# Attention in units of up to three pairs of key blocks over six score banks, one bank for the values' sum, division from PSUM

**Profiler page.** How to read it: one execution, slowest core, us unless ns; L and a number is a source line. 1 busy time by engine, 2 the same in 40 slices (tenths; PEclk the granted TensorE clock), 3 DMA queues, 4 the chain that set the end, 5 groups by cost and what they waited for, 6 DMA issues and landing times.

```text
span 4509.8 us, 59244 instructions; the slowest of 8 cores (4501.4 to 4509.8 us)
## 1 busy us (share of the span) xinstructions
PE 4387.1 (97%) x21022; PEld 1883.1 (42%) x21448; DVE 2842.3 (63%) x3808; ACT 2304.0 (51%) x3064; POOL 90.4 (2%) x172
## 2 busy tenths in 40 slices
PE   6999999999999999999999999999999999999998
PEld 2344444444444444434444444444444444443333
DVE  5646566566766776776646465766657666766661
ACT  5453637355374474565435354453744636536632
POOL 1010100000000000000000000000000000000000
PEclk9999999999999999999999999999999999999999
DMA  9778776564533422422444443434234233232233
GB/s 182 180 133 197 146 177 139 140 176 122 167 98 118 161 89 86 145 81 80 171 149 167 140 162 122 166 113 161 85 119 154 94 121 116 89 126 80 85 108 135
DMA packets 144577, 594.85 MB, mean 132 GB/s; under 512 B 16416, under 2 KB 16416, under 8 KB 138400
## 3 DMA queue, kind: packets, MB, share of 16 engines
q1 hardware_dynamic: 120096, 504.71, 32.4%
q0 software_dynamic: 24192, 86.32, 11.9%
HBM read 615.42 MB, written 61.87 MB: 150 GB/s over the span
## 4 chain that ended last, share of the span: by engine, by line
PE 87%; DVE 6%; ACT 3%; issue 2%; DMA 1%; POOL 0%; DVEq 0%; SPq 0%; ACTq 0%; POOLq 0%
PE ps L539 20%; PE ps L524 19%; PE ps L592 10%; PE ps L570 9%; PE ps L460 7%; PE ps L577 6%; PE ps L496 5%; PE ps L406 4%; PE ps L508 3%; DVE h L1011 2%; DVE wsum L1082 2%; PE ps L472 1%; ACT PT L810 1%; DVE pooled L1086 1%; PE ps L483 1%
## 5 line engine op out<-in xcount | busy, mean ns | idle before, releaser
L810 ACT ACTIVATE PT<-ps 128x1024 bf16<-128x1024 f32 (+3 forms) x1152 | 1033.0, 948 | 753.8 <-PE ps L577 741.1
L1177 DVE TENSOR_TENSOR es<-es,PT 128x1024 f32<-128x1024 f32 (+3 forms) x1024 | 1151.8, 1125 | 112.0 <-ACT PT L810 87.2
L539 PE MATMUL ps<-fT,ring 128*128 128x512 bf16 x4004 | 924.8, 380 | 15.8 <-ACT rs L795 6.7
L524 PE MATMUL ps<-h,ring 128*128 128x512 bf16 x3956 | 918.2, 380 | 14.6 <-issue 4.7
L539 PEld LDWEIGHTS ps<-fT,ring 128*128 128x128 bf16 x4096 | 378.4, 98 | 531.9 <-issue 113.7
L524 PEld LDWEIGHTS ps<-h,ring 128*128 128x128 bf16 x4064 | 373.8, 98 | 533.3 <-issue 124.5
L570 PE MATMUL ps<-qabs,ckvn 128*128 128x512 bf16 (+3 forms) x2256 | 547.5, 361 | 8.4 <-ACT PT L810 4.4
L592 PE MATMUL ps<-PT,ckvtok 128*128 128x512 bf16 (+2 forms) x2252 | 547.1, 362 | 6.1 <-ACT oraw L819 2.3
L1209 DVE TENSOR_TENSOR fT<-rb 128x512 bf16<-128x512 f32 x256 | 177.3, 692 | 591.2 <-ACT rb L830 591.0
L759 ACT ACTIVATE sq<-xb 128x1024 bf16<-128x1024 f32 x192 | 201.7, 1052 | 579.3 <-DVE xb L1215 326.7
L508 PE MATMUL ps<-h,ring 128*128 128x512 bf16 x2009 | 447.6, 380 | 4.8 <-DMA ring<-wst 2.1
(11 more groups left out here) (104 smaller groups left out, 2907.1 us busy)
## 6 DMA issues: line engine op xcount, KB each, us to landing
ring<-wsc SPq DMA_DIRECT2D x708, 512.0 KB, 3.4
ring<-wst POOLq DMA_DIRECT2D x156, 512.0 KB, 6.4
xb<-x SPq DMA_DIRECT2D x31, 2048.0 KB, 10.1
out<-xb SPq DMA_DIRECT2D x15, 2048.0 KB, 10.0
wsc<-ring SPq DMA_DIRECT2D x48, 512.0 KB, 6.3
posi<-pos SPq DMA_DIRECT2D x16, 256.0 KB, 4.3
wsc<-stg SPq DMA_DIRECT2D x6, 512.0 KB, 5.2
xb<-x SPq DMA_DIRECT2D x4, 512.0 KB, 9.1
```

The lines of the kernel that those rows point to most:

```text
L524: m = e.matmul(out=bank(b), lhsT=sl[:, 8 * (k % 2) + kc, :], rhs=h2[:, kc, :], start=(kc == 0), stop=(kc == 7))
L539: m = e.matmul(out=bank(b), lhsT=sl[:, 8 * (r % 2) + kc, :], rhs=fT[:, 8 * r + kc, :], start=(r == 0 and kc == 0), stop=(r == 3 and kc == 7))
L810: act.at(e.activation(out=PT[u % NPT][:, :, off:512], in_=ps[:, 2 * x:2 * x + 2, off:512], func=AF.Exp, scale=SCALE), "s_pe", n.of("s_pe", ...
L1177: dve.at(e.tensor_tensor(out=es[:, :, off:512], in0=es[:, :, off:512], in1=P[:, :, off:512], op=ALU.add), "es_dve", n.of("es_dve", before) ...
```

**Old kernel.**

- time, median of 3 runs: 4642.62 us
- the three runs: 4511.11, 4642.62, 4857.63 us
- span of the profiled execution (slowest core; all eight 4501.4 to 4509.8 us): 4509.8 us
- TensorE matmuls busy: 4387.1 us, 97%
- TensorE weight loads busy: 1883.1 us, 42%
- VectorE busy: 2842.3 us, 63%
- ScalarE busy: 2304.0 us, 51%
- mean granted TensorE clock of the cores: 0.993 to 0.995
- chain that ended last, TensorE's share: 87%

**Task.**

```python
def block(i):                                  # one block of 128 queries, 8 heads, S = 4096
    qn, qr = q_nope[:, start:start+128], q_rope[:, start:start+128]
    sc = (einsum('bqhd,bkhd->bhqk', qn, k_nope)
          + einsum('bqhd,bkd->bhqk', qr, k_rope)).astype(float32) * scale
    p = softmax(where(k_idx <= q_idx, sc, -inf)).astype(v.dtype)
    return einsum('bhqk,bkhd->bqhd', p, v)
...
x = x + (gate_a * a + gate_b * bm) @ w_out     # a: pooling mixer, bm: attention
hm = rmsnorm(x, g_mlp)
x = x + square(relu(hm @ w_mlp_in)) @ w_mlp_out
return rmsnorm(x, g_final)
```

**Modification.**

- For chunks 2 to 7 of a sequence a unit (a batch) is up to three pairs of score tiles over six banks (0 to 5); bank 6 takes the values' sum and bank 7 an MLP output group; other MLP groups and the row sums borrow the two banks of the unit's first pair after their exponentials. Chunks 0 and 1 keep units of up to two pairs, two banks for the values' sums (6, 7) and two others (4, 5).
- The heads go one by one: a pair is two key blocks of one head (in one place per two heads, a block of each), and the two narrowest diagonal blocks share a bank. A second copy of the rotated query with its halves swapped (`qx`, two DMAs per chunk) serves the 64-row matmuls.
- The copies of the values' sum to SBUF (`raw_output`) are gone; the division reads PSUM, head by head, and the next head's first value matmul on that bank waits for it (`o_dve`).
- The values of a unit come after the scores and the first half of the MLP share of the next unit; in the first attention the norm of chunk 1 moves behind the heads.

```diff
+    qx = sb("qx", [128, 4, T], BF16)
...
-    esb = sb("esb", [128, 2, T], BF16)
-    oraw = sb("oraw", [128, 2, T], F32)
+    esb = [sb("esb%d" % i, [128, T], BF16) for i in range(2)]
...
+    def span(c, kb):
+        if kb == 4 * c + 3:
+            return 128, 256, 384
+        off = offset(c, kb)
+        return off, 512, off
+    def batches_of(c):
+        out = []
+        for g in range(4):
+            a, b = 2 * g, 2 * g + 1
+            if c == 0:
+                out += [[((a, (0,)), (b, (0,))), ((a, (1,)), (b, (1,)))], [((a, (2, 3)), (b, (2, 3)))]]
+                continue
+            first = [((a, (kb,)), (a, (kb + 1,))) for kb in range(0, 4 * c, 2)]
+            first += [((a, (4 * c + 1,)), (a, (4 * c + 2, 4 * c + 3))), ((a, (4 * c,)), (b, (0,)))]
+            second = [((b, (kb,)), (b, (kb + 1,))) for kb in range(1, 4 * c, 2)]
+            second += [((b, (4 * c + 1,)), (b, (4 * c + 2, 4 * c + 3)))]
+            for part in (first, second):
+                m = -(-len(part) // (3 if c > 1 else 2))
+                out += [part[len(part) * r // m:len(part) * (r + 1) // m] for r in range(m)]
+        return out
...
+            tiles = late + [(pair[x][0], q, x, pair[x][1]) for q, pair in numbered[-1] for x in range(2)]
+            late = []
+            if c > 0 and tiles[-1][0] != tiles[-2][0]:
+                late = [tiles.pop()]
+            stages.append(sorted(tiles, key=lambda t: t[0]))
...
+    def shares(ci, u):
+        nb = nbatches(ci)
+        if u == 0:
+            return range(HEAD), range(0)
+        total = GROUPS - HEAD - TAIL
+        g0, g1 = HEAD + total * (u - 1) // (nb - 1), HEAD + total * u // (nb - 1)
+        half = g0 + (g1 - g0 + 1) // 2
+        for k in range(max(g0 + 1, 33), g1):
+            if k % 4 == 0:
+                half = k
+        return range(g0, half), range(half, g1 + (TAIL if u == nb - 1 else 0))
...
+    def pbank(ci, h):
+        return 6 if ci % nch > 1 else 6 + h % 2
+    def place(i):
+        wide = i % nch > 1
+        pairs = [(0, 1), (2, 3), (4, 5)][:3 if wide else 2]
+        others = [7] if wide else [4, 5]
+        held = None
+        for u in range(nbatches(i)):
+            taken = [pairs.pop(0) for part in batch(i, u)]
+            for (q, pair), b in zip(batch(i, u), taken):
+                SBANK[i, q] = b
+            pairs += taken[1:] + taken[:1]
+            spare = [b for b in others if b != held] + list(taken[0])
+            for half in range(2):
+                if half == 1 and u > 0:
+                    for h in ended(i, u - 1):
+                        DBANK[i, h] = spare[0]
+                        spare = spare[1:] + spare[:1]
...
+                for k in shares(i, u)[half]:
+                    if k < 32:
+                        GBANK[i, k] = spare[0]
+                        spare = spare[1:] + spare[:1]
+                        continue
+                    if k % 4 == 0:
+                        held = others[(k - 32) // 4 % len(others)]
+                        spare = [b for b in spare if b != held]
+                    GBANK[i, k] = held
+                    if k % 4 == 3:
+                        spare.append(held)
+                        held = None
...
+        def scores(i, u):
             c = i % nch
+            for q, pair in batch(i, u):
+                for x, (h, kbs) in enumerate(pair):
+                    b = SBANK[i, q][x]
+                    last = claim(b, "exp_act", (i, q))
+                    for kb in kbs:
+                        lo, hi, q0 = span(c, kb)
+                        m = e.matmul(out=ps[:, b, lo:hi], lhsT=ckvn[:, 128 * kb:128 * (kb + 1)], rhs=qabs[:, h, q0:q0 + hi - lo],
+                                     start=(kb == kbs[0]), stop=False)
+                        free(m, last)
+            for q, pair in batch(i, u):
+                for r in range(2):
+                    for x, (h, kbs) in enumerate(pair):
+                        if r < len(kbs):
+                            turned = qr if h % 2 == x else qx
+                            lo, hi, q0 = span(c, kbs[r])
+                            m = e.matmul(out=ps[:, SBANK[i, q][x], lo:hi], lhsT=krT[64 * x:64 * (x + 1), 128 * kbs[r]:128 * (kbs[r] + 1)],
+                                         rhs=turned[64 * x:64 * (x + 1), h // 2, q0:q0 + hi - lo], start=False, stop=(kbs[r] == kbs[-1]))
+                m.then_inc(S["s_pe"], n.step("s_pe", (i, q)))
...
+            for h, q, x, kbs in value_tiles(i, u):
+                if begins(i, q, x):
+                    last = claim(pbank(i, h), "o_dve", (i, h))
+                    if last:
+                        pe.wait_ge(last[0], n.of(*last))
+                for kb in kbs:
+                    lo, hi, q0 = span(c, kb)
+                    m = e.matmul(out=ps[:, pbank(i, h), q0:512], lhsT=ckvtok[:, kb, :], rhs=PT[q % NPT][:, x, lo:hi],
+                                 start=begins(i, q, x), stop=(ends(i, q, x) and kb == kbs[-1]))
...
+            pe.wait_ge("qx", n.of("qx", i))
+            for u in range(nbatches(i)):
+                scores(i, u)
+                ahead, behind = shares(i, u)
+                for k in ahead:
                     mlp_group(i, k)
+                if u > 0:
+                    for h in ended(i, u - 1):
+                        row_sum(i, h, DBANK[i, h])
+                    values(i, u - 1)
+                for k in behind:
+                    mlp_group(i, k)
+                if (N1 in ahead or N1 in behind) and i + 1 < N:
+                    norm_sum(i + 1, "n1", NBANK[i + 1])
+            values(i, nbatches(i) - 1)
 
...
+            for u in range(8):
+                if u % 2 == 0:
+                    pe.wait_ge("q_act", n.of("q_act", (0, u + 1)))
+                    pe.wait_ge("qr_dve", n.of("qr_dve", (0, u // 2, 3)))
+                scores(0, u)
+                for k in FIRST[u]:
                     gate_tile(0, k)
+                if u > 0:
+                    for h in ended(0, u - 1):
+                        row_sum(0, h, DBANK[0, h])
+                    values(0, u - 1)
+            values(0, 7)
+            for h in (6, 7):
+                row_sum(0, h, DBANK[0, h])
+            if N > 1:
+                norm_sum(1, "n1", NBANK[1])
...
+        def denominators(i, h, b):
+            if (i, h) >= (0, 2):
+                act.wait_ge("o_dve", n.of("o_dve", (i, h - 2) if h > 1 else (i - 1, NH - 2 + h)))
+            act.at(e.activation(out=rs[:, h % 2, :], in_=bank(b), func=AF.Ln), "den_pe", n.of("den_pe", (i, h))).then_inc(
+                S["den_act"], n.step("den_act", (i, h)))
+            act.at(e.activation(out=rs[:, h % 2, :], in_=rs[:, h % 2, :], func=AF.Exp, scale=-1.0),
+                   "den_act", n.of("den_act", (i, h))).then_inc(S["den_act"], n.step("den_act", (i, h, "r")))
+        def exponentials(i, u):
+            for q, pair in batch(i, u):
+                lo = 128 * max(0, min(kbs[0] - 4 * c if len(kbs) == 1 else 1 for h, kbs in pair))
+                if q >= NPT:
+                    for x in range(2):
+                        act.wait_ge("pv_pe", n.of("pv_pe", (i, q - NPT, x)))
+                    act.wait_ge("es_dve", n.of("es_dve", (i, q - NPT)))
+                b0, b1 = SBANK[i, q]
+                act.at(e.activation(out=PT[q % NPT][:, :, lo:512], in_=ps[:, b0:b1 + 1:b1 - b0, lo:512], func=AF.Exp, scale=SCALE),
+                       "s_pe", n.of("s_pe", (i, q))).then_inc(S["exp_act"], n.step("exp_act", (i, q)))
 
...
+        def row_done(i, h, x, y):
+            if (i, h) >= (0, 2):
+                dve.wait_ge("den_pe", n.of("den_pe", (i, h - 2) if h > 1 else (i - 1, NH - 2 + h)))
+            if y is not None:
+                added(i, esb[h % 2][:], es[:, x, :], es[:, y, :], (i, h, "b"))
+            else:
+                dve.at(e.tensor_copy(out=esb[h % 2][:], in_=es[:, x, :]), "es_dve", n.n.get("es_dve", 0)).then_inc(
+                    S["es_dve"], n.step("es_dve", (i, h, "b")))
...
-        def divided(i, p):
-            dve.wait_ge("den_act", n.of("den_act", (i, p, "r")))
-            nm = 2 * (i % nch) + 2
-            dve.wait_ge("s_pe", n.of("s_pe", (i, (p + 1) * nm - 1, 1, 1)))
-            dve.at(e.tensor_tensor(out=qabs[:, 2 * p:2 * p + 2, :], in0=oraw[:], in1=rs[:], op=ALU.mult),
-                   raw(i), n.of(raw(i), (i, p))).then_inc(S["o_dve"], n.step("o_dve", (i, p)))
...
+        def divided(i, h):
+            dve.wait_ge("den_act", n.of("den_act", (i, h, "r")))
+            u, q, x = ENDS[i % nch][h]
+            dve.at(e.tensor_tensor(out=qabs[:, h, :], in0=bank(pbank(i, h)), in1=rs[:, h % 2, :], op=ALU.mult),
+                   "pv_pe", n.of("pv_pe", (i, q, x))).then_inc(S["o_dve"], n.step("o_dve", (i, h)))
 
...
+            for u in range(nbatches(i)):
+                ahead, behind = shares(i, u)
+                qs = [q for q, pair in batch(i, u)]
+                for q in qs[:2]:
+                    row_add(i, q)
+                for k in ahead:
```

(222 more changed lines are left out.)

327 lines of the change are left out of this document (133 added, 194 removed).

**Predicted.** TensorE was taken to bound the kernel; 32 us from switches and 5 from waits, against 8 for the norm and 5 for bank waits, net about 25 off 4510: 4485 us, range 4440 to 4555.

**Effect.** Run time went up by 0.71%.

The changed kernel took 4537.9 to 4545.3 us where the kernel before takes 4508.8 to 4511.1 us: the ratio is 1.0071 (95% interval 1.0056 to 1.0085), slower by about 32 us. The plain medians, 4544.18 us after and 4576.86 us before, contain runs in which one die had a lower clock, and are not compared.

The account below looks back on a forecast made before the run.

Parts of the forecast that it names:

- TensorE bounds the kernel and its work stays the same: Whole kernel, attention stage included: matmuls busy for 97% of the span, with TensorE's columns left as they were.
- save switches between full-height and 64-row matmuls: TensorE's matmul stream: 416 units instead of 576, about 0.2 us per unit for two switches, saving 32 us.
- the norm of the second chunk behind the first attention: After the first attention: chunk 1's norm sum, scaling and folds line up, costing some 8 us.
- the dropped copies on VectorE: Values' sum: 64 copies of 1.22 us each dropped, relieving VectorE without moving the end.
- the allowance of 5 us: Single banks for the values and an MLP output: starts can wait for a division or residual add, costing 5 us.
- the waits of scores and MLP groups on exponentials and Ln: TensorE's waits of 4.4 + 6.7 + 2.8 us before the change may fall by another 5 us.
- The forecast's way to the other side: VectorE's in-order queue late at 96 heads and 96 MLP outputs, 0.8 us each, 150 us, giving 4635 us.

**Why the prediction was wrong.**

- That TensorE bounds the kernel and its work stays the same: held. The span less the time beyond pure issue is 4294.4 us before and 4294.6 us after, on one core of each whose record is complete.
- That fewer units (a unit is a batch of score tiles between two switches) save switches between full-height and 64-row matmuls, 160 units at 0.2 us, 32 us: held. A unit's two switches take 96 and 92 ns beyond pure issue, in the kernel before and in the changed one, so 160 units fewer are 30 us. The Trainium skill, TensorEngine Tiling (Array Packing), Key Properties, says that changing the tiling mode drains TensorE. The trace agrees in so far as every change of height costs some 0.09 us here; the drain itself is not seen in it. The time beyond pure issue at these steps fell further, from 117.0 to 79.3 us, but 8 us of that are waits, mostly for the logarithm of a row sum, that moved to another step. With two kinds of wait taken away (the edits are told below) the kernel took 0.9958 of the time of the one before, so the saving reaches the time once less eats it.
- That the norm of the second chunk behind the first attention costs about 8 us: the wait is there, 7.2 us before its sum (at 113.9 us) and 0.9 us after it, but other waits of that stage went, such as 10.1 us in which row sums waited for ScalarE's gates. Net it cost less: time beyond the pure issue of matmuls in the first 131 us was 45.3 us instead of 39.4 on the two cores compared, and over all cores with a complete record the medians are 42.7 and 39.4.
- That the dropped copies on VectorE do not move the end: held. VectorE's busy time fell by 26 us and the kernel became slower.
- The step that failed first and most is the allowance of 5 us for starts that "can wait for a division or a residual add", now that there is one bank for the values' sum and one for an MLP output. The wait of MLP outputs for the residual add was 32.1 us in 26 places; the kernel before had none. The wait of the values for the division was 4.8 us, all of it in the first attention, where two banks take turns, and so none of it from the single bank. I had compared durations (Ln, reciprocal, division) with the work between and had not placed the add in VectorE's program: behind the second row add of the unit and its masks (a full-width row add takes 1.22 us), with only the values' 1.3 us on TensorE to hide it when an output follows an output.
- A second step failed: that the waits of scores and MLP groups on exponentials and Ln (13.9 us before) would fall by 5 us. They rose to 30.3 us. MLP groups borrow two of the score banks now and wait for their exponentials, 13.1 us in 11 places; between one MLP matmul and the next 25.8 us beyond pure issue were lost against 10.7. MLP outputs wait 10.1 us in 6 places for the Ln of a row sum that took their bank, and scores 4.0 us for a Ln and 3.1 us for exponentials.
- The forecast's way to the other side named this very queue, but with 0.8 us at every one of 192 places, 150 us. It was some 1.2 us at 26 places: only where a unit holds the end of one output and the start of the next. Which units do is fixed by the counts, and so the attention stage of the third and sixth chunk of a sequence paid nothing and that of the fourth 5.9 us.

The main cause of the measured 32 us is VectorE's program order on the single MLP output bank. With the residual add issued before the second row add of such units, and nothing else changed, the kernel took 4502.1 us (a single time) instead of 4537.9 to 4545.3, less than the kernel before with its 4509.7 to 4510.3 us; with the row sum also kept off the next output's bank it took 4488.5 to 4493.0 us, a ratio of 0.9958 (0.9941 to 0.9975) of the kernel before, while the bank of the row sum alone gave 1.0062. Between the last two only the place of the add differs. Going back to four score banks, two banks for the values' sums and two output banks gave 1.0093: the waits for the residual add were gone, but so was the saving at the switches, and the scores lost 27 us more to waits for ScalarE. What was not tried is a kernel in which MLP groups do not borrow score banks; that the 15 us more between MLP matmuls come from the borrowing rests on the named releaser of the waits (the exponentials) and on the fall to 10.5 us with four score banks and two output banks, where MLP groups still borrow, but in turn with two banks of their own instead of one. That cause is argued and not shown.

**What to carry to other kernels.**

When a change leaves one buffer where there were two, the price is not the length of the instruction that frees it but its place in the freeing engine's program: write down what stands ahead of it at the moment the bank becomes free, and what the bound engine has to do until it wants the bank again. A queue with 38% idle time can still be late at every such place, and moving one short instruction forward can be worth more than all the work taken off that engine. Book the time step by step from start to start; it shows a real saving (30 us here) under a net loss. Look at the single steps too: a sum over steps (37.7 us here) can hold waits that have only moved. And count the instructions of the record before two busy times are compared.

**What the runs showed of the hardware.**

Going from full-height matmuls to two 64-row matmuls side by side and back cost TensorE 0.19 us per round trip with the clock granted at 0.994: the first step was 96 ns longer than its issue and the second 92 ns, each as the median. Both medians were the same in the kernel before (568 and 564 such steps behind the first 131 us) and in the changed one (408 of each), that is with units of four or of up to six full-height matmuls between the switches. Two 64-row matmuls on the two halves of the rows, with different right-hand tiles for the halves (`qr` and `qx`), started within 0.01 us of each other (both at 801.94 us in the changed kernel's timeline).
